# A gated linear-attention mixer: key copies ahead of the gates' logarithms, output-gate projections between the two directions' states, and modulation rows in float32 in four column groups

**Profiler page.** How to read it: one execution, slowest core, us unless ns; L and a number is a source line. 1 busy time by engine, 2 the same in 40 slices (tenths; PEclk the granted TensorE clock), 3 DMA queues, 4 the chain that set the end, 5 groups by cost and what they waited for, 6 DMA issues and landing times.

```text
span 4918.9 us, 56960 instructions
## 1 busy us (share of the span) xinstructions
PE 4669.9 (95%) x23084; PEld 3699.5 (75%) x23084; DVE 2581.9 (52%) x4439; ACT 1881.7 (38%) x2808; POOL 190.5 (4%) x354
## 2 busy tenths in 40 slices
PE   7999888999998899999999999998999999989999
PEld 4877666778877778888888788566788888766887
DVE  5555545445898856664444543443443443357442
ACT  5656444332336632322222432353432322256331
POOL 0000000000000011210000000000000000000000
PEclk8999998999999999999999999998999999989999
DMA  4222223323436765653443333211233333311332
GB/s 154 65 66 89 66 79 110 115 84 111 135 122 178 204 208 186 189 161 119 121 124 111 91 98 91 69 59 51 85 99 92 97 99 91 129 41 31 99 93 84
DMA packets 269653, 528.19 MB, mean 107 GB/s; under 512 B 149116, under 2 KB 149380, under 8 KB 268752
## 3 DMA queue, kind: packets, MB, share of 16 engines
q1 hardware_dynamic: 109584, 390.22, 25.5%
q0 software_dynamic: 28320, 97.63, 6.1%
q10 hardware_dynamic: 131488, 36.70, 2.9%
HBM read 465.96 MB, written 58.52 MB: 107 GB/s over the span
## 4 chain that ended last, share of the span: by engine, by line
PE 87%; DVE 7%; ACT 3%; issue 2%; DMA 1%; DVEq 0%; SPq 0%; POOL 0%; ACTq 0%; POOLq 0%
PE bank L206 26%; PE bank L207 26%; PE bank L208 26%; PE bank L1342 1%; PE bank L1897 1%; PE bank L1925 1%; DVE arena L2003 1%; DVE arena L1567 1%; PE bank L1802 1%; PE bank L1909 1%; DVE r L192 1%; PE bank L780 1%; DMA gates_dram<-arena 1%; DVE arena L1051 1%; DMA arena<-in_ada_w_dram 0%
## 5 line engine op out<-in xcount | busy, mean ns | idle before, releaser
L206 PE MATMUL bank<-r,r 128*128 128x512 f32 (+2 forms) x5792 | 2276.9, 393 | 40.4 <-DVE r L283 8.8
L207 PE MATMUL bank<-r,r 128*128 128x512 f32 (+2 forms) x5792 | 2254.6, 389 | 0.0
L208 PE MATMUL bank<-r,r 128*128 128x512 f32 (+2 forms) x5792 | 2254.2, 389 | 0.0
L192 DVE TENSOR_TENSOR r<-arena,r 128x1024 fp32r<-128x1024 f32 (+2 forms) x751 | 902.8, 1207 | 1002.9 <-ACT r L182 1002.3
L206 PEld LDWEIGHTS bank<-r,r 128*128 128x128 f32 x5792 | 1098.3, 190 | 295.1 <-issue 53.4
L207 PEld LDWEIGHTS bank<-r,r 128*128 128x128 f32 x5792 | 1098.5, 190 | 234.8 <-issue 6.0
L208 PEld LDWEIGHTS bank<-r,r 128*128 128x128 f32 x5792 | 1097.4, 189 | 234.7
L182 ACT ACTIVATE r<-arena 128x1024 fp32r<-128x1024 f32 (+2 forms) x751 | 776.7, 1041 | 1246.1 <-PE bank L208 1212.3
L1583 DVE SCALAR_TENSOR_TENSOR arena<-bank,arena 128x512 f32<-128x512 f32 x256 | 188.4, 748 | 171.4 <-PE bank L208 171.4
L1759 DVE TENSOR_TENSOR arena<-arena,bank 128x512 f32<-128x512 f32 x88 | 60.6, 689 | 214.9 <-PE bank L208 209.0
L1435 ACT ACTIVATE r<-arena 128x512 fp32r<-128x512 f32 x128 | 81.0, 633 | 237.5 <-DVE arena L1617 237.5
(11 more groups left out here) (326 smaller groups left out, 3209.0 us busy)
## 6 DMA issues: line engine op xcount, KB each, us to landing
arena<-in_pu_dram SPq DMA_DIRECT2D x128, 512.0 KB, 3.7
arena<-in_pv_dram SPq DMA_DIRECT2D x128, 512.0 KB, 3.7
arena<-in_wf_dram SPq DMA_DIRECT2D x64, 512.0 KB, 3.7
gates_dram<-arena ACTq DMA_DIRECT2D x8, 4096.0 KB, 24.3
arena<-gates_dram POOLq DMA_DIRECT2D x128, 256.0 KB, 3.0
arena<-in_ada_w_dram SPq DMA_DIRECT2D x48, 512.0 KB, 4.5
arena<-in_f1g_dram SPq DMA_DIRECT2D x44, 512.0 KB, 3.6
arena<-in_f1u_dram SPq DMA_DIRECT2D x44, 512.0 KB, 3.6
```

Of the source, the lines that this page charges most:

```text
L192: dve.e.tensor_tensor(lo[:, 0:w], raws[n % NRAW][:, 0:w], hi[:, 0:w].bitcast(F32), ALU.subtract).then_inc(s_lo, 1)
L206: pe.e.matmul(o, l[0], r[0], start=start, stop=False)
L207: pe.e.matmul(o, l[0], r[1], start=False, stop=False)
L208: return pe.e.matmul(o, l[1], r[0], start=False, stop=stop)
```

**Old kernel.**

| what | value |
| --- | --- |
| time, median of 3 | 4920.78 us |
| profiled execution, time | 4920.69 us |
| its span in the profile | 4918.9 us |
| granted TensorE clock, mean | 0.976 of full |
| TensorE busy | 4669.9 us (95%) |
| VectorE busy | 2581.9 us (52%) |
| ScalarE busy | 1881.7 us (38%) |
| a weight's high half, ScalarE (L182) | 751 times, 1041 ns each |
| a weight's low half, VectorE (L192) | 751 times, 1207 ns each |
| load of a weight of the stream (512 KB) | 3.7 us from issue to landing |
| load of a modulation weight (512 KB) | 4.5 us |

**Reference program.**

```python
# modulation: 6 * 1024 numbers for the latent (c) and for the context (c_ctx)
mod = silu(c) @ ada_w + ada_b
# one head, one direction: 512 tokens in 8 chunks of 64; s0 comes from 256 context tokens
b = cumsum(log_g, axis=3)
scores = (q * exp(b - b_ref)) @ (k * exp(b_ref - b)).T
o_intra = tril(scores) @ v
state = exp(b_last) * state + (k * exp(b_last - b)).T @ v
o = o_intra + (q * exp(b)) @ state
# hg: f = lb + (1 - lb) * sigmoid(z); k = 1 - f; log_g = log(f)
# gla: log_g = log_sigmoid(gr @ gk_w + gk_b) / 16
y = rmsnorm(o_fwd + flip(o_bwd)) * silu(gate)
```

**Modification.** Modulation weights are used as they are: no halves are made of them, TensorE waits for their load alone, and the raw buffer is released by TensorE's last matmul on it. A row is made of 8 float32 matmuls with 32 stationary columns, two of which are the inputs; four partial sums lie in four groups of 32 partitions, and the transposing matmuls that follow add them. On ScalarE and VectorE the logarithm of the forget gate (in gla heads its exponentials and logarithms) and what follows it move behind the copies of the turned keys and behind the masks of the scores. On TensorE the projection of an output gate moves from behind the states of both directions to behind those of one.

```diff
-        def weights(srcs):
+        def weights(srcs, as_is=False):
             stream.extend(srcs)
+            plain.extend(as_is for _ in srcs)
             return len(stream)
+
+        def split_before(n):
+
+            return n - sum(plain[0:n])

         def sp_weights(sp):
             for n, src in enumerate(stream):
-                sp.wait_ge(s_lo, n - NRAW + 1)
+                if n >= NRAW:
+                    if plain[n - NRAW]:
+                        sp.wait_ge(s_used, n - NRAW + 1)
+                    else:
+                        sp.wait_ge(s_lo, split_before(n - NRAW) + 1)
                 sp.e.dma_start(raws[n % NRAW][:, 0:src.shape[1]], src).then_inc(s_raw[n % NRAW], 16)
...
         def act_high(act, times=1):
             for _ in range(times):
                 n = n_hi[0]
-                if n < len(stream):
-                    w = stream[n].shape[1]
+                if n < len(stream) and not plain[n]:
+                    w, p = stream[n].shape[1], split_before(n)
                     act.wait_ge(s_raw[n % NRAW], 16 * (n // NRAW + 1))
-                    act.wait_ge(s_used, n - NPAIR + 1)
-                    act.e.activation(pairs[n % NPAIR][0][:, 0:w], raws[n % NRAW][:, 0:w], ACTF.Copy).then_inc(s_hi, 1)
+                    if p >= NPAIR:
+                        act.wait_ge(s_used, max(j for j in range(n) if split_before(j + 1) == p - NPAIR + 1 and not plain[j]) + 1)
+                    act.e.activation(pairs[p % NPAIR][0][:, 0:w], raws[n % NRAW][:, 0:w], ACTF.Copy).then_inc(s_hi, 1)
...
         def dve_low(dve, times=1):
             for _ in range(times):
                 n = n_lo[0]
-                if n < len(stream):
-                    w = stream[n].shape[1]
-                    hi, lo = pairs[n % NPAIR]
-                    dve.wait_ge(s_hi, n + 1)
+                if n < len(stream) and not plain[n]:
+                    w, p = stream[n].shape[1], split_before(n)
+                    hi, lo = pairs[p % NPAIR]
+                    dve.wait_ge(s_hi, p + 1)
                     dve.e.tensor_tensor(lo[:, 0:w], raws[n % NRAW][:, 0:w], hi[:, 0:w].bitcast(F32),
                                         ALU.subtract).then_inc(s_lo, 1)
...
         def pe_weight(pe):
             n = n_pe[0]
             n_pe[0] += 1
-            pe.wait_ge(s_lo, n + 1)
-            return pairs[n % NPAIR]
+            if plain[n]:
+                pe.wait_ge(s_raw[n % NRAW], 16 * (n // NRAW + 1))
+                return raws[n % NRAW]
+            p = split_before(n)
+            pe.wait_ge(s_lo, p + 1)
+            return pairs[p % NPAIR]
...
-        silc = alloc(16)
-        sil4 = alloc_r(32).rearrange("p (k j) -> p k j", j=4)
-        sil3 = silc.rearrange("p (k j) -> p k j", j=2)
+        silc = alloc(2 * KT + 30)
...
-        mod_used = {b: weights([I["ada_w"][b, q4] for q4 in range(4)]) for b in range(4)}
+        mod_used = {b: weights([I["ada_w"][b, q4] for q4 in range(4)], True) for b in range(4)}

         def pe_mod_row(pe, b, bank):
+
+
             for q4 in range(4):
-                hi, lo = pe_weight(pe)
-                for k in (2 * q4, 2 * q4 + 1):
-                    c = slice(512 * (k % 2), 512 * (k % 2) + 512)
-                    if k == 0:
-                        pe.e.matmul(bank[0:4, :], sil4[:, k, :], hi[:, c], start=True, stop=False)
-                    t = pe.e.matmul(bank[0:2, :], sil4[:, k, 0:2], lo[:, c], start=False, stop=False)
-                    if k:
-                        t = pe.e.matmul(bank[0:4, :], sil4[:, k, :], hi[:, c], start=False, stop=k == KT - 1)
+                w = pe_weight(pe)
+                for j in range(2):
+                    k = 2 * q4 + j
+                    g = 32 * (k % 4)
+                    t = pe.e.matmul(bank[g:g + 32, :], silc[:, 2 * k:2 * k + 32], w[:, 512 * j:512 * j + 512], start=k < 4,
+                                    stop=k > 3)
                 t.then_inc(s_used, 1)
...
         def pe_mod_turn(pe, b, bank):
             pe.wait_ge(s_row, b + 1)
             for n in range(4):
-                t = pe.e.matmul(bank[:, 2 * n:2 * n + 2], mrow[0:4, 128 * n:128 * n + 128], comb[0:4, :], start=True,
+                t = pe.e.matmul(bank[:, 2 * n:2 * n + 2], mrow[:, 128 * n:128 * n + 128], comb, start=True,
                                 stop=True)
             t.then_inc(s_rowT, 1)
...
         def act_mod_row(act, b, bank):
             act.wait_ge(s_used, mod_used[b])
             act.wait_ge(s_rowT, b)
-            act.e.activation(mrow[0:4, :], bank[0:4, :], ACTF.Copy).then_inc(s_row, 1)
+            act.e.activation(mrow, bank, ACTF.Copy).then_inc(s_row, 1)
...
-            act.e.activation(silc, col("c", 0, 16), ACTF.Silu).then_inc(s_sil, 1)
-            act.wait_ge(s_sil, 1)
-            act.e.activation(sil4[:, :, 0:2], sil3, ACTF.Copy).then_inc(s_sil, 1)
+            act.e.activation(silc[:, 0:2 * KT], col("c", 0, 16), ACTF.Silu).then_inc(s_sil, 1)
...
         def dve_first(dve):
+            dve.e.memset(silc[:, 2 * KT:], 0.0)
...
-            dve.e.tensor_tensor(comb[0:4, :], ident[0:4, 0:2], ident[0:4, 2:4], ALU.add)
+            dve.e.tensor_reduce(comb, ident.rearrange("p (g q) -> p q g", g=4)[:, 0:2, :], AX, ALU.add)
...
-            dve.wait_ge(s_sil, 2)
-            dve.e.tensor_tensor(sil4[:, :, 2:4], sil3, sil4[:, :, 0:2].bitcast(F32), ALU.subtract).then_inc(s_sil, 1)
...
+                if d < nv[j]:
+                    in_ring(("g", j, d), s_sg, cv[j] + d + 1)
             for v in range(nv[j]):
-                in_ring(("g", j, v), s_sg, cv[j] + v + 1)
                 wat["g", j, v] = weights([I["wf"][WF["hg" if j < 8 else "gg"] + (j if j < 8 else 2 * (j - 8)) + v]])
             if j >= 4:
                 in_ring(("mr", j), s_row, j + 1)
-                mod_used[j] = weights([I["ada_w"][j, q4] for q4 in range(4)])
+                mod_used[j] = weights([I["ada_w"][j, q4] for q4 in range(4)], True)
...
@@ -761,8 +772,8 @@
                         t = pe.e.matmul(two[c % 2][:, w:w + dv], mkt[d][p:p + 64, 128 * (c // 2):128 * (c // 2) + 128],
                                         Vt[p:p + 64, c // 2, v0:v0 + dv], start=True, stop=True)
                     t.then_inc(s_stp, 1)
-            for v in range(nv[j]):
-                pe_proj(pe, 1, KT, hl, pe_bank(pe, "g", j, v))
+                if d < nv[j]:
+                    pe_proj(pe, 1, KT, hl, pe_bank(pe, "g", j, d))
...
@@ -837,7 +848,9 @@
             act.wait_ge(s_dd, 7 * (m - 2) + 6)
             act.e.activation(mf[d][:, 0:S], bank("f", j, d, 0), ACTF.Sigmoid)
             act.e.activation(mf[d][:, S:768], bank("f", j, d, 1)[:, 0:C], ACTF.Sigmoid).then_inc(s_f, 1)
-            act.wait_ge(s_fa, 2 * m + 1)
+
+        def act_forget_log(act, j, d):
+            act.wait_ge(s_fa, 2 * (2 * j + d) + 1)
             act.e.activation(mg_[d], mf[d], ACTF.Ln).then_inc(s_lga, 1)
...
         def act_prelude_a(act, j):
...
                 act.e.activation(mf[0][:, 0:S], bank("f", j, 0, 0), ACTF.Copy)
                 act.e.activation(mf[0][:, S:768], bank("f", j, 0, 1)[:, 0:C], ACTF.Copy).then_inc(s_f, 1)
+
+        def act_prelude_a2(act, j):
+            if j < 8:
+                act_forget_log(act, j, 0)
+            else:
                 h = j - 8
                 for d in range(2):
...
         def act_mixer(act):
...
+            act_prelude_a2(act, 0)
             act_forget(act, 0, 1)
+            act_forget_log(act, 0, 1)
             act_decays(act, 0, 0)
             act_decays(act, 0, 1)
...
                     act_prelude_a(act, j + 1)
                 act_core1(act, j)
                 if j < 11:
+                    act_prelude_a2(act, j + 1)
                     act_decays(act, j + 1, 0)
                 act_core2(act, j)
                 if j >= 4:
@@ -936,6 +957,7 @@
                     act_mod_row(act, j, bank("mr", j))
                 if j + 1 < 8:
                     act_forget(act, j + 1, 1)
+                    act_forget_log(act, j + 1, 1)
...
             dve.e.tensor_scalar(mf[d], mf[d], oml[:, n:n + 1], lb[:, n:n + 1], ALU.mult, ALU.add).then_inc(s_fa, 1)
-            dve.wait_ge(s_lga, m + 1)
+
+        def dve_forget_rest(dve, j, d):
+            dve.wait_ge(s_lga, 2 * j + d + 1)
             dve.e.tensor_scalar(mf[d], mf[d], -1.0, 1.0, ALU.mult, ALU.add).then_inc(s_fa, 1)
...
         def dve_prelude_a(dve, j):
...
+
+        def dve_prelude_a2(dve, j):
+            if j < 8:
+                dve_forget_rest(dve, j, 0)
+            else:
+                h = j - 8
                 for d in range(2):
...
@@ -1040,6 +1070,8 @@
             dv = 128 * nv[j]
             for d in range(2):
                 m = 2 * j + d
+                if d < nv[j]:
+                    dve_low(dve)
                 dve.wait_ge(s_s0, m + 1)
                 dve.wait_ge(s_dx, 5 * m + 4)
                 for g, span in enumerate(groups(j)):
...
         def dve_mixer(dve):
...
                 if j:
```

(9 more changed lines are left out.)

**Effect.** The kernel now needs 0.94% less time.

The changed kernel takes 4875.64 us (median of 4 runs, 4873.41 to 4877.53), the kernel before 4920.21 us over the same runs: a ratio of 0.9906, 95% interval 0.9894 to 0.9917, that is 44.6 us less. The profiled execution has a span of 4874.2 us and a mean granted clock of 0.977; before it was 4918.9 us and 0.976.

A forecast was written before the change was run, and what follows sets the result against it. TensorE was taken to bound the mixer; 16 + 9 + 16 + 9 - 6 = 44 us less there, plus perhaps 5 us in the first 70 us, gave 4872 us, range 4835 to 4903.

The forecast's parts named there:

- Key copies ahead of the logarithms: In the mixer, TensorE's 24 us wait for ScalarE's copies of turned keys falls to about 8: 16 us less.
- A gate projection between the directions: In the mixer, 24 matmuls give VectorE some 5 us to free banks; 14 us wait falls to about 5: 9 less.
- Rows: Eight mixer modulation rows: 16.4 us of low-half waits gone, 9 us shorter matmuls, 6 us given back to later weight loads.
- A row's matmuls: In each modulation row, 16 matmuls (3.8 us) become 8 in float32, estimated at 2.7 us: 1.1 us saved.
- First stage: In the first 70 us, rows follow loads and ScalarE; 16 weights less to copy bring perhaps 5 us.
- The way to a slower end, quarters that do not overlap: Float32 row quarters run serially: 7.8 us a row, twelve rows 48 us more; slower given chance 0.05.

**Why the time came out as forecast, and where its steps did not.**

The forecast was 4872 us, from 44 us less in the mixer and 5 us less in the first stage. Measured were 4875.64 us; the mixer, from the first transposes of turned keys to the last transposes of outputs, became 38.9 us shorter, and the time ahead of it 7.4 us. That the total came so near is in good part luck: of the 44 us, 35 were to come from shorter waits of TensorE and 9 from shorter matmuls, and measured were 14.2 us less idle time and 24.7 us less busy time.

The main cause of the gain is the order of work on VectorE and TensorE around the state updates. The output gate's projection between the two directions keeps TensorE busy while VectorE finishes decays and makes the first direction's updates. That is worth 20.5 us (18.7 us of it in the mixer), but only where no low half, the rest of a weight that VectorE computes for a later projection, stands ahead of the updates of the last four heads. With the projection moved and the low half ahead of the updates the kernel was 8.9 us slower than before; with the half moved back behind them it was 20.5 us faster. The half needs ScalarE's high half, which stands behind ScalarE's copy of the second direction's first state, and TensorE makes that state only after the moved projection; so the updates behind the half waited too. Adding the copies of the turned keys ahead of the logarithms made it 34.4 us faster, and the float32 rows as well 44.6. In the change the half is not moved back: in heads 4 to 11 the call that makes a low half there comes upon a row's weight, and since rows in float32 need no halves, it is empty; heads 0 to 3, where it is not, had the same length with the projections moved alone as before (39.4 us from head to head). So the rows make the moved projection pay. Without the rows the change gained 20.0 us instead of 44.6, and moving the low halves back brought 14.4 of those 24.6 us without any float32 row. The Trainium skill, PSUM — Partial Sum Buffer, section "Engine vs sequencer instructions", says that the queues of ScalarE and VectorE are strictly first in, first out; the trace agrees: with the projections moved alone VectorE stood idle for 3.02 us in front of the low half, with the updates behind it.

Point by point:

- **Key copies ahead of the logarithms, forecast 16 us.** Alone they brought 17.6 us (15.4 us of it in the mixer), on top of the projections with late halves 13.9 us (12.9). The size held, the account did not: the wait of 24.3 us was to fall to 8 and fell to 0.0, while alone half of it came back in the wait for state updates (14.4 to 26.5 us), which the forecast had left as it was.
- **A gate projection between the directions, forecast 9 us from a shorter wait for banks.** This step failed. It counted the bank wait alone and left out where the low half moved to: on its own the part cost 8.9 us, with the half out of the way it gained 20.5 us. It also left out that TensorE's matmuls get shorter where waits go: with the half out of the way 12.7 us of idle time and 6.0 us of busy time were gone from the mixer.
- **Rows, forecast 16.4 us of waits and 9 us of matmuls less, 6 us given back to the loads behind them.** This step failed by its last two terms. The matmuls of the eight rows took 35.5 us before and 15.1 after, 20.4 us less: the forecast took 3.8 us for every row, which held in heads 8 to 11 (3.9 us), while those of heads 4 to 7 ran in part at a lower clock behind their waits and took 4.6 to 5.4 us. In return much more came back than 6 us. With the rows alone the mixer was as long as before (683.2 against 683.1 us), and the projections behind three of the rows waited 16.0 us, about what the rows had. In the whole change the projections wait 28.0 us instead of 9.3, the output's matmuls 7.1 us and the key transposes 4.2 us where they hardly waited before, some 30 us in all. The held buffers are the cause of the 15.9 us that the projections wait for low halves: the queue of the loads waited for the row's matmuls, up to 37.0 us at a time, and with one load for each row instead of four these waits were gone and the mixer 8.7 us shorter. On top of the other two parts the rows were worth 7.3 us in the mixer.
- **A row's matmuls, 2.7 us estimated.** Measured 1.92 us. The estimate took the 8 records of a half-width group as 8 matmuls; they were 4, as a float32 matmul leaves two records. Doubled to 5.4 us the estimate would have been far off for quarter-width matmuls, so its nearness is luck.
- **First stage, 5 us.** Measured 7.4 us up to head 0's key transposes, 8.6 us with the rows alone. ScalarE's and VectorE's busy time in the first 70 us fell by 12 us each, and TensorE's did not, as the forecast read it.
- **The way to a slower end, quarters that do not overlap, 7.8 us a row**, did not come: a row took half of the 3.8 us of before. Its price too counted the two records of one matmul as two matmuls.

So the mixer's sum of 44 us was near the 38.9 us because a gates term that was 10 us too small (9 us against 18.7) stood against a rows term that was 12 us too large (19 us against 7.3) and a copies term 3 us too large (16 against 12.9). The first stage gave 2 us more than its 5.

What stays open: why the output's matmuls of head 7 wait 7.1 us for state updates in the change, and how much of the rows' return other than the 15.9 us goes back to the held buffers, was not tried apart. The 1.6 us given back behind the mixer are within what that part of the program varies between traces.

**What to carry to other kernels.**

Before work is moved on one engine, look up on every other engine what is moved with it: a call that keeps a weight stream in step can put a wait ahead of the chain that was to be hidden, and here that decided between 8.9 us lost and 20.5 us gained. A buffer that is released by its last user instead of by a copy moves the wait to whatever is loaded behind it: here three projections waited 15.9 us for such loads. Deeper buffering may be worth a look before the copies are dropped; it was not tried here. A wait that goes can shorten the matmuls behind it as well, so count busy time and idle time apart. Parts of a change that are timed alone need not add: here -16 us in sum became -45 us.

**What the runs showed of the hardware.**

A float32 matmul has two records in the profile, 192 for the 96 of the rows, so a count of records is no count of matmuls for that type. Behind a wait of 5.37 us TensorE's granted clock was 0.50 (1.2 GHz) for the next 2.3 us, where it had been 1.00 before the wait, so a wait costs more than its own length.

Eight float32 matmuls of 128x32 stationary by 512 columns, spread over four groups of 32 output partitions, took 1.92 us from the first start to the last end. The nearest in one group are two records of a single float32 matmul of 32x128 by 512 columns, in the kernel before:

```profile
497.85 1.02 PE L716 MATMUL bank<-arena 32*128 32x512 f32 x2
498.71 0.59 PE L717 MATMUL bank<-arena 32*128 32x256 f32 x2
```

The next matmul starts 0.86 us after it, so eight in a row are an estimated 6.9 us, 3.6 times the 1.92 us. The Trainium skill, TensorE: Matmul & The Clock Gate, "Part 3: Packing small matmuls — row/col tiling", states a measured speedup of 2.38 for three column tiles of 32 by 512 columns. That the quarters ran side by side fits the trace, but no run put all eight into one group, so the share of the packing was not measured.
